# Down projection and second layer norm: the 128-token sample tile moved to fourth place, the last 512 tokens split into two tiles of 256

**Profiler page.** The page is one execution under the profiler, slowest core; times in us unless marked ns, Lnnn a source line. Parts: engine busy times, 40 slices in busy tenths (PEclk is TensorE's granted clock), DMA queues, the critical chain, the costliest instruction groups (busy, mean ns, idle before and its releaser), DMA issues.

```text
span 1482.4 us, 26467 instructions; the slowest of 8 cores (1467.7 to 1482.4 us)
## 1 busy us (share of the span) xinstructions
PE 1233.4 (83%) x8920; PEld 661.7 (45%) x8920; DVE 708.4 (48%) x1473; ACT 566.0 (38%) x894; POOL 212.2 (14%) x172
## 2 busy tenths in 40 slices
PE   1457998897788674999998787799999999899993
PEld 0234655555455531444443344454444444344453
DVE  0466878888888746222221367532222221124445
ACT  4223534544454322233333455524323223423333
POOL 0113233333323200121211022200000000000000
PEclk9876878999999686999999898799999999999995
DMA  9951442443253368222124632333121202723211
GB/s 276 316 158 59 144 119 86 144 145 116 89 172 110 101 25 19 65 78 72 50 86 135 234 115 72 127 115 143 58 85 58 68 21 70 256 98 114 71 58 72
DMA packets 80227, 163.06 MB, mean 110 GB/s; under 512 B 19808, under 2 KB 42464, under 8 KB 70368
## 3 DMA queue, kind: packets, MB, share of 16 engines
q1 hardware_dynamic: 80096, 161.36, 36.3%
HBM read 134.09 MB, written 27.26 MB: 109 GB/s over the span
## 4 chain that ended last, share of the span: by engine, by line
PE 66%; DVE 13%; issue 9%; DMA 6%; ACT 4%; DVEq 1%; POOL 0%; SPq 0%; ACTq 0%; POOLq 0%
PE PS L366 49%; PE PS L613 9%; DVE arena L816 5%; DVE arena L817 5%; PE PS L500 3%; ACT arena L635 2%; DMA arena<-wada 2%; DVE arena L822 1%; DMA arena<-xT 1%; PE PS L567 1%; DMA arena<-win 1%; DMA arena<-wd 1%; DVE arena L873 1%; DMA arena<-spT 1%; PE PS L460 1%
## 5 line engine op out<-in xcount | busy, mean ns | idle before, releaser
L366 PE MATMUL PS<-arena 128*128 128x512 bf16 (+1 forms) x4320 | 877.3, 363 | 84.6 <-DVE arena L822 24.3
L366 PEld LDWEIGHTS PS<-arena 128*128 128x128 bf16 x4320 | 393.7, 101 | 506.9 <-issue 164.0
L816 DVE TENSOR_TENSOR arena<-arena,PS 128x512 bf16<-128x512 f32 (+3 forms) x230 | 174.4, 763 | 243.7 <-PE PS L366 227.1
L817 DVE SCALAR_TENSOR_TENSOR arena<-arena,PS 128x128 f32<-128x128 f32 (+1 forms) x336 | 136.7, 408 | 214.7 <-ACT arena L754 95.9
L817 DVE SCALAR_TENSOR_TENSOR arena<-PS,arena 128x512 f32<-128x512 f32 (+2 forms) x146 | 98.3, 685 | 180.9 <-PE PS L613 100.8
L613 PE MATMUL PS<-arena 128*128 128x512 bf16 (+1 forms) x880 | 176.2, 361 | 1.2 <-DVE arena L816 0.7
L783 ACT ACTIVATE arena<-PS 128x512 f32<-128x512 f32 (+1 forms) x110 | 58.4, 532 | 216.0 <-PE PS L366 216.0
L635 ACT ACTIVATE arena<-arena 128x2048 bf16<-128x2048 f32 (+2 forms) x68 | 116.9, 1728 | 39.1 <-DMA arena<-wd 11.3
L613 PEld LDWEIGHTS PS<-arena 128*128 128x128 bf16 x880 | 81.0, 103 | 81.3 <-issue 7.6
L768 ACT ACTIVATE arena<-arena 128x512 bf16<-128x512 f32 (+1 forms) x80 | 44.8, 560 | 151.3 <-DVE arena L817 129.8
L754 ACT ACTIVATE arena<-PS 128x512 f32<-128x512 f32 (+1 forms) x80 | 41.6, 532 | 150.8 <-PE PS L366 141.4
(11 more groups left out here) (70 smaller groups left out, 804.4 us busy)
## 6 DMA issues: line engine op xcount, KB each, us to landing
arena<-wada SPq DMA_DIRECT2D x24, 1024.0 KB, 7.8
arena<-wgu SPq DMA_DIRECT2D x22, 1024.0 KB, 5.9
arena<-win SPq DMA_DIRECT2D x18, 1024.0 KB, 9.6
arena<-xT SPq DMA_DIRECT2D x8, 2048.0 KB, 17.9
arena<-wd SPq DMA_DIRECT2D x16, 704.0 KB, 4.2
nhs<-arena SPq DMA_DIRECT2D x8, 1024.0 KB, 5.6
arena<-wmb SPq DMA_DIRECT2D x8, 1024.0 KB, 6.0
x1s<-arena SPq DMA_DIRECT2D x4, 2048.0 KB, 7.9
```

The lines of the kernel that those rows point to most:

```text
L366: i = e.matmul(out, lhsT=wv[:, k, col:col + 128], rhs=act[:, k, c0:c0 + n], start=k == 0, stop=k == kc - 1)
L816: TT = lambda out, in0, in1, op: e.tensor_tensor(out=out, in0=in0, in1=in1, op=op)
L817: STT = lambda out, in0, sc, in1, op0, op1: e.scalar_tensor_tensor(out=out, in0=in0, scalar=sc, in1=in1, op0=op0, op1=op1)
```

**Timings so far.**

| | before |
|---|---|
| median of 3 runs | 1492.97 us (1490.47 to 1647.1) |
| profiled execution, own time | 1483.98 us |
| its span, slowest core | 1482.4 us (cores: 1467.7 to 1482.4) |
| TensorE matmul busy | 1233.4 us, 83% |
| VectorE busy | 708.4 us, 48% |
| ScalarE busy | 566.0 us, 38% |
| down-projection matmuls (L613) | 176.2 us busy, 880 instructions |
| granted TensorE clock, last two of 40 slices | 0.9 and 0.5 of full speed |

**Reference program.**

```python
h = x * (1 + sc2) + sh2
ffn = (jax.nn.silu(h @ w_gate) * (h @ w_up)) @ w_down
x = layer_norm(ALPHA * x + g2 * ffn, ln2_g, ln2_b)
```

**Patch.** The last stage gets its own list of tiles, `DTILES`, with first token, tokens, row of activation tiles and offset in it: three tiles of 512, then the sample tile, then tokens 1536 to 1791 and 1792 to 2047. It has 48 steps in place of 40. The four norm pieces of the third tile, which come at the steps of the sample tile and after, stand two steps apart instead of one; their steps are 27, 29, 31 and 33, while the sample tile has steps 24 to 31. The small chain of the sample tile stands at step 33, that of the first tile of 256 at step 41. The buffers of x, the loads and the stores follow the new list.

```diff
+DTILES = [(0, 512, 0, 0), (512, 512, 1, 0), (1024, 512, 2, 0), (2048, 128, 4, 0), (1536, 256, 3, 0), (1792, 256, 3, 256)]
...
-        XD += [carve_at(yhg_off + i * 16384, 4096 if i < 2 else 1024, F32) for i in range(3)]
+        XD += [carve_at(yhg_off + o, 8 * n, F32) for o, n in ((0, 512), (16384, 128), (16384 + 4096, 256), (32768, 256))]
...
+        LT = [[n for (_, n) in TILES], [n for (_, n, _, _) in DTILES]]
+        ND = 8 * len(DTILES)
         LAGS = {0: (3, 6, 4, 7), 1: (1, 3, 2, 4)}
...
             lp, lb, ls, lq = LAGS[which]
+            apart = lambda ti: 2 if which and ti == 2 else 1
             at = {}
-            for ti in range(5):
+            for ti in range(len(LT[which])):
...
                     at.setdefault(8 * ti + 7 + ls, []).append(("small", ti, 0))
                     for q in range(4):
-                        at.setdefault(8 * ti + 7 + lq + q, []).append(("piece", ti, q))
+                        at.setdefault(8 * ti + 7 + lq + apart(ti) * q, []).append(("piece", ti, q))
...
                     for q in range(4):
-                        at.setdefault(8 * ti + 8 + lq + q, []).append(("piece", ti, q))
+                        at.setdefault(8 * ti + 8 + lq + apart(ti) * q, []).append(("piece", ti, q))
...
-                if d < 40:
-                    ti, j = d // 8, d % 8
-                    c0, n = TILES[ti]
+                if d < ND:
+                    j = d % 8
+                    _, n, ti, a0 = DTILES[d // 8]
...
-                        i = e.matmul(PS[d % 4][:, :n], lhsT=wv[:, kc % 11, :], rhs=AT[kc][ti], start=kc == 0, stop=kc == 21)
+                        i = e.matmul(PS[d % 4][:, :n], lhsT=wv[:, kc % 11, :], rhs=AT[kc][ti][:, a0:a0 + n], start=kc == 0, stop=kc == 21)
...
-                if ti < 4:
+                if ti != 4 - which:
                     STT(X[:, j, :n], PS[o % (4 if which else 2)][:, :n], mcol(pk + j), X[:, j, :n], ALU.mult, ALU.add).then_inc(sem, 1)
...
-            for ti in range(5):
-                c0, n = TILES[ti]
+            for ti in range(6):
+                c0, n, _, _ = DTILES[ti]
                 if ti < 3:
                     e.wait_ge(s["dn"], 8 * ti + 8)
-                    load_xd(ti + 2)
+                    load_xd((2, 3, 5)[ti])
+                    if ti == 1:
+                        load_xd(4)
                 e.wait_ge(s["yl"], 8 * ti + 8)
-                e.dma_start(out=o_yT[:, :, c0:c0 + n], in_=XD[ti][:, :, 0:n]).then_inc(s["yst"], 16)
+                e.dma_start(out=o_yT[:, :, c0:c0 + n], in_=XD[ti]).then_inc(s["yst"], 16)
```

More of the change, by code:

```diff
@@ L321, in build_nc @@
                  "mg", "ta", "tm", "mrg", "out", "xo", "rbq", "lns", "lnv", "lnc", "lnb", "lnm", "lnx", "ht", "xa", "xsp",
-                 "xr0", "xr1", "xr2", "ff", "fs", "at", "dn", "xd", "xl0", "xl1", "xl2", "xl3", "xl4", "yl", "yst"]
+                 "xr0", "xr1", "xr2", "ff", "fs", "at", "dn", "xd", "xl0", "xl1", "xl2", "xl3", "xl4", "xl5", "yl", "yst"]
         names += ["stg%d" % i for i in range(NSTG)]
         s = {n: es.enter_context(nc.semaphore(n)) for n in names}
+        LT = [[n for (_, n) in TILES], [n for (_, n, _, _) in DTILES]]
+        ND = 8 * len(DTILES)
         LAGS = {0: (3, 6, 4, 7), 1: (1, 3, 2, 4)}
@@ L548, in ln_part @@
                 kind, ti, k = part
-                c, nt = 5 * which + ti, TILES[ti][1] // 128
+                c, nt = 5 * which + ti, LT[which][ti] // 128
                 if kind == "pair":
@@ L759, in ln_part @@
                 kind, ti, k = part
-                c, n = 5 * which + ti, TILES[ti][1]
+                c, n = 5 * which + ti, LT[which][ti]
                 X = XD[ti] if which else XR[ti % 3]
@@ L1141, in evict @@
                 ti, j = o // 8, o % 8
-                n = TILES[ti][1]
+                n = LT[which][ti]
                 sem, psem, pk = (s["xd"], s["dn"], 40) if which else (s["xo"], s["out"], 16)
@@ L1323, in load_xd @@
             def load_xd(ti):
-                c0, n = TILES[ti]
-                e.dma_start(out=XD[ti][:, :, 0:n], in_=d_x1[:, :, c0:c0 + n]).then_inc(s["xl%d" % ti], 16)
+                c0, n, _, _ = DTILES[ti]
+                e.dma_start(out=XD[ti], in_=d_x1[:, :, c0:c0 + n]).then_inc(s["xl%d" % ti], 16)
             load_xd(0)
@@ L1329, in _ @@
             load_xd(1)
-            for ti in range(5):
-                c0, n = TILES[ti]
+            for ti in range(6):
+                c0, n, _, _ = DTILES[ti]
                 if ti < 3:
                     e.wait_ge(s["dn"], 8 * ti + 8)
-                    load_xd(ti + 2)
+                    load_xd((2, 3, 5)[ti])
+                    if ti == 1:
+                        load_xd(4)
                 e.wait_ge(s["yl"], 8 * ti + 8)
-                e.dma_start(out=o_yT[:, :, c0:c0 + n], in_=XD[ti][:, :, 0:n]).then_inc(s["yst"], 16)
-            e.wait_ge(s["yst"], 16 * 5)
+                e.dma_start(out=o_yT[:, :, c0:c0 + n], in_=XD[ti]).then_inc(s["yst"], 16)
+            e.wait_ge(s["yst"], 16 * 6)
             e.wait_ge(s["nps"], 16 * 8)
```

**Effect.** About level: a run takes 0.48% more time than it did.

The changed kernel took 1497.13 us (median of 10 runs, 1491.67 to 1654.29), the kernel before 1489.95 us (10 runs, 1486.0 to 1649.57). The ratio is 1.0048, 95% interval 1.0031 to 1.0064: slower by about 7 us. The longest runs of both are executions in which a die ran at a lower clock; the ratio leaves them out.

A forecast was written before the change was run, and what follows sets the result against it. It took TensorE's matmuls to bound 512-token steps, and VectorE's small chain and pieces to stall shorter ones. Last 512 tile, sample tile and tail, 87 us, would become 100, 13 more: likeliest 1505 us, from 1494 to 1516.

The forecast's parts named there:

- The direction: Whole kernel: slower, by 13 us in the sum; chances faster by over 2% 0.01, within 2% 0.94, slower by over 2% 0.05.
- the two stops in the tiles of 256: Last stage, steps 33 and 41: broadcasts hold TensorE about 6 and 3.5 us; the tiles cost 28 and 25 us.
- the sample tile: Last stage: 13 us for its first three steps, then some 11 with three pieces spread over five, 24 us.
- the strongest way to end not slower: Last stage: TensorE, running ahead up to three banks, absorbs both new stalls; sample tile shrinks to 15 us, giving 1487 us.
- the term for the last 512 tile of the kernel before: Last stage before the change: 41 us, in 41 + 27 + 19 = 87 with sample tile and tail.
- The time forecast: Whole changed kernel: likeliest 1505 us, from 1494 to 1516.
- The end: Tail on 256 tokens: broadcast twice 0.80, pieces about 5.4, longer copies, 1 MB store, less one eviction instruction: 23 us.
- The stop behind the fourth piece: Step 33: piece ahead of the sample tile's small chain, 2.5 + 5.9 against 2.6; that broadcast holds TensorE about 6 us.
- The clock as a cause by itself: Stated risk: beside stalls 22 matmuls took 2.51 instead of 1.39; such a fall would now hit wider matmuls.
- the count of matmuls: Rival in the split-only run: twice as many matmuls with weight loads cost it; steps of 22 matmuls over 2.8 us.

**Why the kernel became slower, and where the prediction was off.**

**The main cause, shown.** The kernel became slower because the last 512 tokens, as two tiles of 256, leave TensorE waiting for VectorE's norm work. They took 52.1 us where one tile of 512 took 44.7. That is 7.4 us of the 7.8 by which the three last parts of the kernel grew together; of the other two, the sample tile gave back 1.9 us and the time behind the last matmul cost 2.1 more. A step of 512 tokens gives TensorE 4.95 us of work, long enough to hide most of what VectorE does beside it. A step of 256 gives 2.50 us, and VectorE's small chain of tiny instructions (5.8 us from the sums to the broadcast) and its pieces don't fit. The matmuls themselves need only 16 x 2.50 = 40.0 us against 8 x 4.95 = 39.6.

Three experiments show it. With sums, chain, broadcast and pieces set some steps later and the sums in two banks, the two tiles took 41.6 us. The same edits in the kernel before brought its 512 tile from 44.7 to 40.9 us, so of the difference of 7.4 us 0.7 was left. The whole stretch then took 90.5 us in the changed kernel and 90.9 in the old one, where it had been 98.6 and 90.8; there the later pieces also cost the old order more behind its last matmul (7.1 us against 4.2), so the equal sums alone would prove less. And with nine of the chain's instructions, 2.4 us, left out of the chain and all else as it was, the changed kernel's stretch fell by some 7.7 us, to 90.8: 2.0 in the sample tile, 0.9 and 2.3 in the tiles of 256, 2.4 at the end. That shows how often the chain is waited for; it isn't the price of the change, because the old kernel waits for its chain too and was not run with a shorter one.

**Which part of the change.** The waits in the tiles of 256 are repaid or not by what stands behind them. The split alone, sample tile last, was not slower (ratio 0.9996, interval 0.9978 to 1.0014): the tiles of 256 cost 8.1 us more than the 512 tile, but the sample tile behind them then stood beside pieces of 1.47 us instead of 2.54 and took 21.5 us instead of 26.9, and the end fell from 19.2 to 17.7. Moving the sample tile forward takes that gift away: with the split and the pieces one step apart in both, it went from 21.5 to 27.3 us, because it again stood beside pieces of a 512 tile, the end went from 17.7 to 21.3, because the norm and store of 256 tokens closed the kernel instead of 128, and the tiles of 256 gave back 2.3: +7.1. Setting the pieces two steps apart gave 0.4 back, which is too little to be sure of. The order alone, with one tile of 512 at the end, cost 11.5 us, because 31.0 us passed after the last matmul instead of 19.2. So the steps of the change add up as split 1.1, order on top 7.1, spacing -0.4, together 7.8.

**What was right.** The direction; the two stops in the tiles of 256 (27.2 and 24.9 us where 28 and 25 were forecast); the sample tile, 25.0 for a forecast of 24. That TensorE could run ahead and absorb the stops was forecast as the strongest way to end not slower; in the changed kernel it can't, and with the sums three steps late it does.

**What failed: the term for the last 512 tile of the kernel before.** The mechanism was right and a size was wrong. The forecast summed last 512 tile, sample tile and end to 41 + 27 + 19 = 87 us for the kernel before and to 100 for the changed one, so 13 us; measured were 90.8 and 98.6, so 7.8. Of these 5.2 us too much, 3.8 lie in the 87: the 512 tile was put at 41 us, eight steps and a broadcast, and took 44.7. The wait of its sums for the chain of the tile before was known from the kernel and got no term, since the norm was held to hide beside steps of 4.95 us. It doesn't hide in full. I had read the tile's regular steps and took them for all eight. This is the irregular one, timeline of the kernel before, slowest core:

```profile
1396.64 4.91 PE L613 MATMUL PS<-arena 128*128 128x512 bf16 x22
...
1402.86 0.16 DVE L817 SCALAR_TENSOR_TENSOR arena<-PS,arena 128x4 f32<-128x4 f32 x1
...
1403.28 0.36 PE L558 MATMUL PS<-arena 128*128 128x1 bf16 x8 [1.73 <-ACT arena L768]
...
1403.63 6.59 PE L613 MATMUL PS<-arena 128*128 128x512 bf16 x22
```

From 1396.64 to 1403.63 are 7.0 us instead of 4.95: the same wait for the sums' bank as in the tiles of 256, 2.0 us. The next 22 matmuls took 6.59 us instead of 4.91, 1.7 more. Together 3.7, just what was missing. The 1.7 are the clock: in the windows 1403.6 to 1405, 1405 to 1407 and 1407 to 1408.5 the granted clock was 0.93, 0.50 and 0.60. The same place on core 3 of the same execution shows the wait without the fall:

```profile
1391.22 0.36 PE L558 MATMUL PS<-arena 128*128 128x1 bf16 x8 [1.72 <-ACT arena L768]
...
1391.58 4.91 PE L613 MATMUL PS<-arena 128*128 128x512 bf16 x22
```

There the tile took 43.0 us at a granted clock of 1.00; on the other seven cores it took 44.4 to 44.8. So this wait was no new cost of short steps. It was paid once in every 512 tile behind the first, on every core, the fall of the clock behind it on most cores in the last one. The split doubled the wait and, at one place, lengthened it.

The time forecast, 1505 us, was also built on 1492.97 us, the median of three runs of the kernel before; ten runs gave 1489.95. That is 3.0 of the 7.9 us by which 1505 lay above the measured 1497.13.

**The end was put too high, by 1.7 us.** The time from the last matmul to the end was forecast at 23 us and took 21.3. Broadcast and pieces came nearly as forecast, 1.44 and 5.65 us (about 1.6 and 5.4). From the end of ScalarE's last instruction to the end of the span there were 5.3 us for a store of 1 MB and 4.3 for 0.5 MB; the rest of my allowance was not there. The sample tile, 1 us over its forecast, and the tiles, 0.9 under it together, nearly cancel.

**The stop behind the fourth piece had the right size and the wrong place.** At step 33 the fourth norm piece of the third 512 tile stands ahead of the sample tile's small chain in VectorE's stream, and the forecast let the broadcast behind that chain hold TensorE for 6 us. In the trace it was the sums of the next tile: 3.92 us idle until the chain's third instruction had read the bank, then 22 matmuls that took 4.85 us instead of 2.56 and covered the rest of the chain, so the broadcast followed at once. 3.9 + 2.3 is 6.2.

**The clock as a cause by itself is out.** The granted clock of the two tiles was 0.88 and 0.94 on the changed kernel's slowest core, and 0.98 and 1.00 when TensorE wasn't stopped, with the same matmuls. Another core had 1.00 in the second tile and still took 24.9 us for it, where 20.7 were enough without the waits. Where the clock fell behind the stop of 3.92 us, the slow matmuls ran beside a chain that had to be waited for in any case.

**Nor is it the count of matmuls.** Doubled at the same number of columns in all, they took 0.4 us more (40.0 against 39.6). The Trainium skill, "TensorE: Matmul & The Clock Gate", section "Wait — 56ns, not 53.3ns?", gives a fixed cost of about 2.5 ns for each matmul at full clock; an estimate from that page is 176 x 2.5 ns = 0.4 us for the added ones, and the trace agrees.

**Why the chain doesn't shrink with the tile.** Its instructions work on 1 to 8 values a partition and take 0.15 to 0.17 us each, whatever the tile; at the end of the kernel it held TensorE for 5.89 us with 128 tokens and for 5.79 with 256. The Trainium skill, "VectorE: DVE Perf Modes", section on the TRN2 errata, states that operations that read SBUF pay a fixed extra latency per instruction; the trace agrees: 0.17 us for 8 elements and 0.29 for 128, both read from SBUF, so sixteen times the elements took less than twice the time.

**Left open.** Whether the second bank or the later lags free TensorE was not tried apart, nor was a shorter chain in the kernel before. Why the clock fell behind the same wait on seven cores and not on the eighth, no run here tells.

**What to carry to other kernels.**

Work that costs the same for each tile (a chain of tiny instructions, a bank handed over) is paid once more with every split; ask first if a step of the smaller tile is still longer than it. In this kernel the small tile did best beside the light norm of another small tile and at the very end, where its own norm is the shortest tail (21.5 and 17.7 us, against 25.0 and 21.3 in the changed order). And read a tile's cost from the start of one tile to the start of the next, not from its regular step times the count: the irregular step is where the waits of the old design stand.

**What the runs showed of the hardware.**

The granted clock fell behind short stops of TensorE. After 3.92 us without matmuls, 22 matmuls of 256 columns took 4.85 us, nearly twice their 2.56, at a granted clock of 0.50, the 1.2 GHz level. A single stop of 1.73 us between matmuls of 512 columns was enough in the kernel before: the clock was 1.00 ahead of it and 0.50 from 1405 to 1407, soon behind it. But it isn't certain to fall: the same stop of 1.72 us left the clock at 1.00 on another core. Without the stops the granted clock over the two tiles was 0.98 and 1.00.

So the same kernel gave two values, nothing between, for the same tile on different cores: the second tile of 256 took 24.9 us on six cores and 26.5 on two, the last 512 tile of the kernel before 44.4 to 44.8 on seven and 43.0 on one. The granted clock was 0.94 in a tile of 26.5 us and 1.00 in one of 24.9; 0.96 in a tile of 44.7 us and 1.00 in the one of 43.0.

And the profile put the 1.73 us of idle time at the sums down to ScalarE, though the copies that these sums read had ended 4.5 us earlier; the order of the semaphores in the program told whose it was.
